# Attention steps taken in pairs: four score banks, values of two steps at once, and two banks instead of four for the gated projection and the convolution

### Which function is being tuned?

```python
proj = (rmsnorm(x) * (1 + scale1) + shift1) @ w_in       # q, k, v, glu_in (a, g), gates
# A: sliding-window attention: chunks of 64 queries, band of 192 keys, a sink per head
m = max(max(s), sink); p = exp(s - m)
p = p / (sum(p) + exp(sink - m));  o = p @ v
# B: z = a * sigmoid(g); causal depthwise convolution of width 31; layernorm; swish; projection
x = x + gate1 * ((sigmoid(g_a) * (o @ w_attn_out) + sigmoid(g_b) * B) @ w_out)
x = x + gate2 * swiglu(rmsnorm(x) * (1 + scale2) + shift2);  y = rmsnorm_final(x)
```

### Which lines change?

Scores of steps n and n+1 are issued together in every second turn, each step in two banks of its own (0 to 3). Values are taken once for two steps, as matmuls of 512 columns instead of 256, and stand right behind those scores. Transposes use bank 4 and values bank 5, and the ring of the pieces has banks 6 and 7 instead of 4 to 7. The pieces are dealt out anew: the second and third "y" of a chunk go together, and every "y" stands at the end of its turn. VectorE takes the reciprocal of the step before ahead of the minimum of this one. Arithmetic and shapes of the rest stay as they were.

```diff
@@ -232,7 +232,8 @@
         self.kcb = cut(30720, [2, 256], BF16)
         self.scb = [cut(31744 + 3088 * i, [4, BAND], F32) for i in range(3)]
         self.pnb = [cut(41008 + 2048 * i, [4, 256], BF16) for i in range(3)]
-        self.PTs = [cut(47152 + 2048 * i, [2, 4, 128], BF16) for i in range(2)]
+
+        self.PTs = cut(47152, [2 * 2, 4, 128], BF16)
         self.smst = cut(51248, [3, 12], F32)
 
         self.zc = [cut(51408 + 2 * ZW * i, [ZW], BF16) for i in range(3)]
@@ -379,27 +380,30 @@
     def pieces_between(self, s):
 
 
+
         order = []
-        y = lambda c: [(("y", c, bi), 8 * (512, 512, 160)[bi]) for bi in range(3)]
+        y = lambda c: [([("y", c, 0)], 512), ([("y", c, 1), ("y", c, 2)], 672)]
         for c in range(8):
             if c == 7:
                 order += y(5)
             for bi in range(3):
                 width = NB_Z[bi][1] - NB_Z[bi][0]
-                order += [(("g", c, bi), width * 8), (("a", c, bi), width * 8)]
+                order += [([("g", c, bi)], width), ([("a", c, bi)], width)]
             if c >= 1:
-                order += [(("z", c - 1, 0), 512)]
+                order += [([("z", c - 1, 0)], 64)]
             if 2 <= c < 7:
                 order += y(c - 2)
-        order += [(("z", 7, 0), 512)] + y(6)
-        halves = 2 * (len(self.attention_steps()) + 3)
+        order += [([("z", 7, 0)], 64)] + y(6)
+        steps = len(self.attention_steps()) + 3
         total = sum(cost for _, cost in order)
-        out = [[] for _ in range(halves)]
+        out = [[] for _ in range(2 * steps)]
         spent = 0
-        for piece, cost in order:
-            out[min(halves - 1, int(spent * halves / total))].append(piece)
+        for run, cost in order:
+            at = (spent + cost / 2) * steps / total
+            n = int(at)
+            out[2 * n + (1 if run[0][0] == "y" or at - n >= 0.5 else 0)] += run
             spent += cost
-        return out
+        return [sorted(pieces, key=lambda piece: piece[0] == "y") for pieces in out]
 
     def out_order(self):
 
@@ -555,10 +559,11 @@
 
         def scores(n):
 
+
             t, j, b = steps[n]
             masked = s == 0 and t == 1
-            banks = [self.claim(h, ("s", s, n, h), self.sig("dve_attn")) for h in range(2)]
-            if n == 0:
+            banks = [self.claim(2 * b + h, ("s", s, n, h), self.sig("dve_attn")) for h in range(2)]
+            if n < 2:
 
                 for ps in banks:
                     for e in range(2):
@@ -586,7 +591,7 @@
 
         def transposes(n):
             pe.wait_ge(self.sig("pool_attn"), ("pn", s, n))
-            ps = self.claim(2, ("pt", s, n), self.sig("dve_attn")).bitcast(BF16)
+            ps = self.claim(4, ("pt", s, n), self.sig("dve_attn")).bitcast(BF16)
             pn = self.pnb[n % 3]
             for half in range(2):
                 for k in range(4):
@@ -595,25 +600,24 @@
             m.then_inc(done.sem, done.count(("pt", s, n)))
 
         def values(n):
-            t, j, b = steps[n]
-            pe.wait_ge(self.sig("dve_attn"), ("pt", s, n))
-            if b == 0:
-                self.claim(3, ("o", s, t, j), self.sig("act_attn"))
-            pts = self.PTs[n % 2]
-            out = self.banks[3].rearrange("p (e b x) -> p e b x", e=2, b=2)
+
+            t, j, _ = steps[n]
+            pe.wait_ge(self.sig("dve_attn"), ("pt", s, n + 1))
+            ps = self.claim(5, ("o", s, t, j), self.sig("act_attn"))
+            out = ps.rearrange("p (b e x) -> p b e x", b=2, e=2)
             for half in range(2):
                 for h in range(2):
                     d = slice(64 * (2 * j + h), 64 * (2 * j + h) + 64)
                     p = slice(64 * h, 64 * h + 64)
-                    rhs = pts[:, half, 2 * h:2 * h + 2, :]
+                    rhs = self.PTs[:, half::2, 2 * h:2 * h + 2, :]
                     if half == 1 or t < 9:
-                        m = nc.tensor.matmul(out[p, :, b, :], lhsT=self.Vt[:, t if t == 9 else t - 1 + half, d], rhs=rhs,
-                                             start=(half == 0 and b == 0), stop=(half == 1), tile_position=(0, 64 * h), skip_group_check=True)
+                        m = nc.tensor.matmul(out[p, :, :, :], lhsT=self.Vt[:, t if t == 9 else t - 1 + half, d], rhs=rhs,
+                                             start=(half == 0), stop=(half == 1), tile_position=(0, 64 * h), skip_group_check=True)
                     else:
                         for e in range(2):
-                            m = nc.tensor.matmul(out[p, e, b, :], lhsT=self.Vc[:, e, d], rhs=rhs[:, e], start=(e == 0 and b == 0), stop=False,
+                            m = nc.tensor.matmul(out[p, :, e, :], lhsT=self.Vc[:, e, d], rhs=rhs[:, :, e, :], start=(e == 0), stop=False,
                                                  tile_position=(0, 64 * h), skip_group_check=True)
-            m.then_inc(done.sem, done.count(("o", s, n)))
+            m.then_inc(done.sem, done.count(("o", s, t, j)))
 
         for n in range(ns + 3):
             if n == 0:
@@ -624,20 +628,25 @@
                     pe.wait_ge(self.sig(e + "_proj"), ("end", s))
                 pe.wait_ge(self.sig("dve_pro"), "hm")
                 pe.wait_ge(self.sig("d_Vc"), (s, 1))
-            if n < ns:
+            if n < ns and n % 2 == 0:
                 scores(n)
+                scores(n + 1)
+            if 4 <= n < ns + 2 and n % 2 == 0:
+                values(n - 4)
+            if 3 <= n < ns + 2 and n % 2 == 1:
+
+                transposes(n - 2)
             for piece in pieces[2 * n] if n else []:
                 self.pe_piece(s, *piece)
-            if n >= 3:
-                values(n - 3)
-            if 2 <= n < ns + 2:
+            if 2 <= n < ns + 2 and n % 2 == 0:
                 transposes(n - 2)
             for piece in pieces[2 * n + 1]:
                 self.pe_piece(s, *piece)
+        values(ns - 2)
 
     def pe_piece(self, s, kind, c, i):
         nc, pe = self.nc, self.pe
-        b = self.ring(4, 4)
+        b = self.ring(6, 2)
         if kind in ("g", "a"):
             done = self.sig("pe_glu")
             v = self.weight(s, f"glu{c // 2}")
@@ -960,21 +969,21 @@
             i.then_inc(done.sem, done.count(("e", s, n)))
 
         def output(n):
-            t, j, b = steps[n]
-            if b == 1:
-                act.wait_ge(self.sig("pe_attn"), ("o", s, n))
-                out = self.attT[:, 2 * j:2 * j + 2, 4 * (t - 1):4 * t, :].rearrange("p b (e u) q -> p b e (u q)", e=2)
-                self.act_copy(out, self.bank(("o", s, t, j)).rearrange("p (e b x) -> p b e x", e=2, b=2), done, ("o", s, t, j))
+            t, j, _ = steps[n]
+            act.wait_ge(self.sig("pe_attn"), ("o", s, t, j))
+            out = self.attT[:, 2 * j:2 * j + 2, 4 * (t - 1):4 * t, :].rearrange("p b (e u) q -> p b e (u q)", e=2)
+            self.act_copy(out, self.bank(("o", s, t, j)).rearrange("p (b e x) -> p b e x", b=2, e=2), done, ("o", s, t, j))
 
         self.act_turn = 0
         for n in range(ns + 3):
             if n < ns:
                 exponent(n)
-            if n >= 3:
-                output(n - 3)
+            if 4 <= n < ns + 2 and n % 2 == 0:
+                output(n - 4)
             for half in range(2):
                 for piece in pieces[2 * n + half]:
                     self.act_piece(s, *piece)
+        output(ns - 2)
 
     def act_tanh(self, out, in_, done, key):
 
@@ -1379,14 +1388,16 @@
 
         def evacuate(n):
             dve.wait_ge(self.sig("pe_attn"), ("pt", s, n))
-            self.dve_copy(self.PTs[n % 2].rearrange("p f k q -> p (f k q)"), self.bank(("pt", s, n)).bitcast(BF16), done, ("pt", s, n))
+            b = n % 2
+            self.dve_copy(self.PTs[:, 2 * b:2 * b + 2].rearrange("p f k q -> p (f k q)"), self.bank(("pt", s, n)).bitcast(BF16), done,
+                          ("pt", s, n))
 
         self.dve_turn = 0
         for n in range(ns + 3):
+            if 1 <= n <= ns:
+                inverse(n - 1)
             if n < ns:
                 minimum(n)
-            if 1 <= n <= ns:
-                inverse(n - 1)
             if 2 <= n < ns + 2:
                 evacuate(n - 2)
             for half in range(2):
```

### Where does the old version spend its time?

How to read it: one execution, slowest core, us unless ns; L and a number is a source line. 1 busy time by engine, 2 the same in 40 slices (tenths; PEclk the granted TensorE clock), 3 DMA queues, 4 the chain that set the end, 5 groups by cost and what they waited for, 6 DMA issues and landing times.

```text
span 1346.3 us, 27585 instructions; the slowest of 8 cores (1340.7 to 1346.3 us)
## 1 busy us (share of the span) xinstructions
PE 1278.5 (95%) x9704; PEld 721.7 (54%) x9704; DVE 594.5 (44%) x1621; ACT 535.3 (40%) x1441; POOL 318.6 (24%) x435
## 2 busy tenths in 40 slices
PE   1699999999999999999999999999999999999997
PEld 1365555555664565565445655555655456666443
DVE  0355666476226422223373466665822632222125
ACT  1455777455215511113262377754621641111013
POOL 1103444310336100001221154441023610000121
PEclk9899999999999999999999999999999999999999
DMA  9917554589651533864537354547433163344223
GB/s 166 212 43 149 117 104 94 100 204 158 123 98 33 94 63 67 153 148 107 129 118 153 79 123 96 110 101 208 79 64 64 33 124 66 74 79 85 47 59 126
DMA packets 36549, 143.09 MB, mean 106 GB/s; under 512 B 7417, under 2 KB 9465, under 8 KB 26805
## 3 DMA queue, kind: packets, MB, share of 16 engines
q0 software_dynamic: 12576, 83.65, 35.6%
q1 hardware_dynamic: 23837, 57.67, 14.9%
HBM read 193.56 MB, written 11.40 MB: 152 GB/s over the span
## 4 chain that ended last, share of the span: by engine, by line
PE 82%; DMA 5%; DVE 4%; ACT 3%; issue 3%; POOL 2%; SPq 1%; DVEq 0%; ACTq 0%; POOLq 0%
PE psum_all L809 24%; PE psum_all L756 16%; PE psum_all L827 11%; PE psum_all L648 9%; PE psum_all L509 5%; DMA wsl<-wg 5%; PE psum_all L667 5%; PE psum_all L594 3%; PE psum_all L778 2%; DVE hT L1258 2%; PE psum_all L610 2%; PE psum_all L579 1%; ACT arena L867 1%; PE psum_all L516 1%; POOL arena L1809 1%
## 5 line engine op out<-in xcount | busy, mean ns | idle before, releaser
L809 PE MATMUL psum_all<-hT,wsl 128*128 128x384 bf16 x2112 | 345.4, 326 | 2.8 <-ACT hT L877 1.2
L809 PEld LDWEIGHTS psum_all<-hT,wsl 128*128 128x128 bf16 x2112 | 205.8, 98 | 140.5 <-issue 5.7
L1600 DVE TENSOR_TENSOR arena<-psum_all,arena 128x384 bf16<-128x384 f32 x132 | 73.4, 558 | 256.7 <-PE psum_all L809 245.6
L827 PE MATMUL psum_all<-wsl,arena 128*128 128x512 bf16 x792 | 172.9, 379 | 0.0
L1113 ACT ACTIVATE arena<-psum_all 128x384 bf16<-128x384 f32 x132 | 64.5, 494 | 259.3 <-PE psum_all L809 256.0
L1756 POOL TENSOR_TENSOR arena<-arena 128x384 bf16<-128x384 f32 (+2 forms) x152 | 123.1, 831 | 140.0 <-DVE arena L1377 140.0
L958 ACT ACTIVATE arena<-arena 128x193 f32<-128x193 f32 x288 | 127.6, 445 | 71.8 <-DVE arena L1370 71.7
L318 POOL DMA_DIRECT2D wsl<-wg x68 | 38.2, 563 | 488.4 <-PE psum_all L809 238.6
L756 PE MATMUL psum_all<-hT,wsl 128*128 128x384 bf16 x768 | 141.0, 327 | 4.8 <-ACT arena L1046 2.2
L648 PE MATMUL psum_all<-hT,wsl 128*128 128x416 bf16 (+2 forms) x768 | 142.7, 331 | 0.0
L756 PE MATMUL psum_all<-arena,wsl 128*128 128x384 bf16 x768 | 141.8, 327 | 0.0
(11 more groups left out here) (133 smaller groups left out, 1320.3 us busy)
## 6 DMA issues: line engine op xcount, KB each, us to landing
wsl<-wg POOLq DMA_DIRECT2D x67, 1024.0 KB, 10.3
arena<-xp SPq DMA_DIRECT2D x34, 512.0 KB, 10.7
wsl<-wd POOLq DMA_DIRECT2D x8, 1408.0 KB, 10.7
yp<-arena SPq DMA_DIRECT2D x16, 512.0 KB, 2.7
arena<-arena SPq DMA_DIRECT2D x64, 78.2 KB, 2.4
arena<-arena SPq DMA_DIRECT2D x64, 78.2 KB, 2.3
arena<-arena SPq DMA_DIRECT2D x64, 78.1 KB, 2.4
arena<-arena SPq DMA_DIRECT2D x64, 78.1 KB, 3.5
```

Source lines behind the costliest of these rows:

```text
L809: m = nc.tensor.matmul(ps[:, 0:384], lhsT=v[:, kc, c0:c0 + 128], rhs=self.hT[:, kc, n0:n1], start=(kc == 0), stop=(kc == 7))
L827: m = nc.tensor.matmul(bank[t][:, :], lhsT=self.actT[:, 11 * kh + kc, 128 * t:128 * t + 128], rhs=v[:, kc, :], start=(kh == 0 and kc == 0) ...
L1600: i = nc.vector.tensor_tensor(out=self.actT[:, 2 * gi + fc, n0:n1], in0=self.bank(key)[:, 0:384], in1=self.sgs[turn % 2], op=ALU.mult)
```

### How fast was the old version?

| what | value |
|---|---|
| time, median of three runs (1345.37 to 1452.92) | 1346.76 us |
| the profiled execution's own time | 1347.85 us |
| its span on the slowest core | 1346.3 us |
| PE busy | 1278.5 us (95%) |
| PEld (weight loads) busy | 721.7 us (54%) |
| DVE busy | 594.5 us (44%) |
| ACT busy | 535.3 us (40%) |
| POOL busy | 318.6 us (24%) |

### Faster or slower?

Slower: a run takes 1.2% more time than it did.

The changed kernel takes 1362.4 us (1361.7 to 1363.2) against 1346.8 us: a ratio of 1.0122, 95% interval 1.0109 to 1.0135, so it is about 16 us slower. The forecast was 8 us faster; the time lies inside the range that was given (1318 to 1368 us), but on its far side. Now and then an execution of any of these kernels is disturbed and takes some per cent longer, as the 1452.92 us listed for the kernel before did; such runs are left out of all times and ratios here.

What follows compares the result with a forecast made beforehand. TensorE was taken to bound the attention stage; 21 us saved on changes of tile shape, less 13 us of waits for the smaller ring, left 8 us, so 1339 us was predicted, range 1318 to 1368 us.

Steps and rivals of the forecast that it cites:

- TensorE bounds the stage of the kernel before: Attention stage, pass two: TensorE counts as busy for 161.9 of 165 us, so time can only come from its stream.
- time is lost in changes of tile shape: TensorE's attention steps: some 86 changes saved at 0.12 us each, 10 us a pass, 21 us for both.
- two banks make TensorE wait once per chunk for 0.8 us, 13 us in all: Ring of the pieces: late ACT or DVE reads cost one 0.8 us wait per chunk, eight chunks a pass, 13 us.
- The way to the other side: Ring, "g" and "a" pairs: 24 a pass wait 1.4 us, 67 us, giving 1393 us; over 2% slower had chance 0.15.

### Why was the prediction wrong?

**The main cause.** The kernel became 16 us slower because the ring of PSUM banks for the GLU and convolution pieces went from four to two. Put into a kernel that is not paired, the smaller ring alone cost about 24 us (1351.9 to 1376.6 us); with the ring back at four and the pairing kept (two steps' scores written over each other in two banks), 13 us came back (ratio to the kernel before from 1.0122 to 1.0023). In the changed kernel's trace TensorE waits 25 us in the two attention stages for reads by VectorE and ScalarE that free a ring bank, where before it did not wait for them.

**That TensorE bounds the stage of the kernel before, and that time is lost in changes of tile shape: right.** The prediction put 0.12 us on each change, 86 fewer in a pass, and 21 us for both. The trace has 77 and 79 fewer, each at about 0.12 us. TensorE's time beyond its columns, waits left out, fell from 21.6 to 11.8 us in pass one and from 19.6 to 10.5 us in pass two, 19 us together. No run shows the whole of this as time. The Trainium skill says, in "TensorEngine Tiling (Array Packing)", section "Key Properties", that a change of tiling mode drains TensorE; the trace agrees in that time is lost there, 0.11 to 0.14 us at most changes in the kernel before, from the starts of neighbouring groups.

**That two banks make TensorE wait once per chunk for 0.8 us, 13 us in all: the step that failed.** The mechanism was the right one and its size was wrong: the waits for ring banks came to 25 us in place of 13. With the 9 us of the next paragraph, waits in the two stages grew by 18.4 and 16.0 us, 34 us. Less the 19 us saved, that is 15 us, which is the loss. The prediction counted one late read per chunk, eight in a pass. In the changed kernel's pass two, about 14 waits of 0.3 us or more end at the read of a piece, the longest 1.7 us. Two things were left out. Late reads are more frequent than one in a chunk: ScalarE and VectorE are busy for less than two thirds of the stage (99 and 96 us of 153 us), but each must do the exponentials, or the minimum and the copy, of its turn before it comes to the pieces. And a reader can wait for TensorE itself: twice in pass two VectorE idled 1.0 us for transposes that stood behind the very piece whose bank it was to free, and TensorE then stood 1.56 us for that bank.

**A term that the prediction did not have.** About 9 of the 34 us are not the ring's. They are mostly values and transposes that wait for the copy of transposes: in pairs, two copies must be through before one group of values. They belong to the loop of the attention, from scores through minimum, exponentials, reciprocal, product and transposes to the values. When the ring was given four banks, the waits for copies, score banks and probabilities came to 21 us in place of 10, for TensorE arrived earlier, and some of the score waits may come from the banks shared in that run. So only 13 of the ring's 25 us came back, and the kernel was still no faster than before. With minimum and exponentials cut to half their columns it went from 1351.9 to 1338.9 us (10 us by the ratios), while the kernel before, cut likewise, took 1343.5 us.

**The way to the other side** that was named, a wait of 1.4 us behind the exponentials for every pair of GLU pieces and 1393 us in the end, was the right kind of wait and too large: the longest waits were as long, but they were rarer, and most of the worst stood at the convolution, behind VectorE's copy and not behind the exponentials.

**What was not the main cause.** Putting the reciprocal ahead of the minimum helped: with the old order the changed kernel took 1370.7 us. The new dealing of the pieces alone cost the kernel before 4 us (ratio 1.0033); what it costs inside the pairs was not measured.

**What stays open.** How fast the pairs would be with their six banks and four for the ring, which are ten, and the kernel has eight; and how the 21 us of loop waits in the run with four ring banks split between the latency of the loop and the score banks that the two steps of a pair share there.

### What carries over to other kernels?

Before PSUM banks are taken from a ring, add up for each reader what stands ahead of the read in its own order, waits for TensorE included, and compare that with the matmul time between two claims of the same bank. A share of busy time does not tell it: here both readers were busy for less than two thirds of the stage. When TensorE is already fed without waits, fewer changes of tile shape are worth their 0.12 us only as far as the engines behind it can follow; here the first thing to give was the ring, and behind it the loop of the attention.

### What was not expected of the hardware?

The order of two short instructions was worth over a third of the whole loss: a 0.17 us reciprocal ahead of four minimum operations or behind them moved the kernel by about 6 us, since the product, the transposes and at last TensorE hang on it. And dealing the convolution's blocks in a row, with fewer changes of shape, made the kernel before slower by 4 us rather than faster.
